# ScalarE's order of copies, activations and weight casts written out for the third block unit of each feed forward

**Profile.** One profiled execution on the slowest core, in us unless ns is written; L12 is line 12 of the kernel. 1 busy time (PEld: TensorE's weight loads), 2 busy tenths in 40 slices (PEclk: granted clock), 3 DMA queues, 4 the chain that ended last, 5 costly groups with the idle time before them and its releaser, 6 DMA issues. The chain is left out here.

```text
span 1294.8 us, 23950 instructions
## 1 busy us (share of the span) xinstructions
PE 1252.6 (97%) x9754; PEld 1203.5 (93%) x9754; DVE 885.6 (68%) x1362; ACT 583.3 (45%) x1050; POOL 149.8 (12%) x154
## 2 busy tenths in 40 slices
PE   7997989999999999999999999999999999999998
PEld 6986757999999999999999999999999999999998
DVE  5899674779847874786864444386798478747853
ACT  6432453245524653464434345642355246534542
POOL 3970000510000000002500000015100000000000
PEclk9999999999999999999999999999999999999999
DMA  7457010332232324232342122124523323242323
GB/s 186 118 72 148 18 56 1 99 115 81 81 116 77 104 74 122 82 99 68 86 131 66 52 68 64 56 66 115 147 71 91 112 77 104 76 126 82 98 69 100
DMA packets 235365, 115.69 MB, mean 89 GB/s; under 512 B 35124, under 2 KB 233224, under 8 KB 235224
## 3 DMA queue, kind: packets, MB, share of 16 engines
q1 hardware_dynamic: 232840, 113.46, 31.9%
q10 hardware_dynamic: 2416, 0.70, 0.4%
HBM read 107.77 MB, written 7.38 MB: 89 GB/s over the span
## 5 line engine op out<-in xcount | busy, mean ns | idle before, releaser
L2193 PE MATMUL ps<-ff_xh,ff_h 128*128 128x272 f32 x720 | 208.3, 289 | 3.6 <-ACT ff_a L2593 2.8
L2194 PE MATMUL ps<-ff_xl,ff_h 128*128 128x272 f32 x720 | 208.7, 290 | 0.0
L2195 PE MATMUL ps<-ff_xh,ff_l 128*128 128x272 f32 x720 | 207.7, 288 | 0.0
L2193 PEld LDWEIGHTS ps<-ff_xh,ff_h 128*128 128x128 f32 x720 | 135.7, 188 | 5.3 <-issue 3.9
L2195 PEld LDWEIGHTS ps<-ff_xh,ff_l 128*128 128x128 f32 x720 | 135.6, 188 | 0.0
L2194 PEld LDWEIGHTS ps<-ff_xl,ff_h 128*128 128x128 f32 x720 | 135.2, 188 | 0.0
L2090 DVE TENSOR_TENSOR wlo<-wraw,whi 128x1024 fp32r<-128x1024 f32 (+1 forms) x60 | 74.0, 1233 | 26.6 <-ACT whi L2085 26.2
L3006 PE MATMUL ps<-xh,whi 128*128 128x272 f32 x400 | 87.1, 299 | 0.0
L2085 ACT CAST whi<-wraw 128x1024 fp32r<-128x1024 f32 (+1 forms) x60 | 59.9, 998 | 60.0 <-PE ps L2195 59.4
L2193 PE MATMUL ps<-ff_xh,ff_tails 128*128 128x272 f32 x288 | 83.2, 289 | 0.0
L2194 PE MATMUL ps<-ff_xl,ff_tails 128*128 128x272 f32 x288 | 83.1, 289 | 0.0
(11 more groups left out here) (629 smaller groups left out, 3524.8 us busy)
## 6 DMA issues: line engine op xcount, KB each, us to landing
ff_raw<-in_w_up SPq DMA_DIRECT2D x72, 256.0 KB, 3.3
ff_raw<-in_w_gate SPq DMA_DIRECT2D x72, 256.0 KB, 4.2
wraw<-in_w_down SPq DMA_DIRECT2D x64, 256.0 KB, 3.0
wraw<-in_w_in_odd SPq DMA_DIRECT2D x48, 256.0 KB, 3.0
wraw<-in_w_down SPq DMA_DIRECT2D x32, 192.0 KB, 2.6
wraw<-in_w_in_even SPq DMA_DIRECT2D x20, 256.0 KB, 4.6
wraw<-in_w_gate SPq DMA_DIRECT2D x16, 256.0 KB, 3.1
wraw<-in_w_up SPq DMA_DIRECT2D x16, 256.0 KB, 3.1
```

Source lines behind the costliest of these rows:

```text
L2193: pe.matmul(out, hi, xh, start=first, stop=False, skip_group_check=onto)
L2194: pe.matmul(out, hi, xl, start=False, stop=False, skip_group_check=onto)
L2195: return pe.matmul(out, lo, xh, start=False, stop=last, skip_group_check=onto)
```

**Timings so far.**

- time, median of 3 runs: 1298.27 us (1297.93 to 1298.41)
- the profiled execution: its own time: 1296.65 us
- the profiled execution: span: 1294.8 us
- TensorE (PE) busy: 1252.6 us, 97% of the span
- VectorE (DVE) busy: 885.6 us, 68%
- ScalarE (ACT) busy: 583.3 us, 45%
- granted clock of TensorE, mean: 0.99

**Computes.**

```python
def swiglu(h, wg, wu, wd):
    return (jax.nn.silu(h @ wg) * (h @ wu)) @ wd
# for each of the two layers, for prompt and samples:
yp = yp + swiglu(rmsnorm(yp, norm_ffn[layer]), w_gate[layer], w_up[layer], w_down[layer])
ys = ys + swiglu(rmsnorm(ys, norm_ffn[layer]), w_gate[layer], w_up[layer], w_down[layer])
```

**Change tried.** In the written-out part of ScalarE's list, `copy_a1(2)` moves ahead of `silu_upper(1)`. The rest of unit 2 is written out as well, in an order of its own, and the loop starts at unit 3.

```diff
         high12(2)
         high31(2)
         high24(2)
+        copy_a1(2)
         silu_upper(1)
+        silu_lower(1)
+        high22(2)
+        copy_v(2)
+        hidden_high(PLAIN + 1)
+        high11(3)
+        high12(3)
+        copy_p5(2)
+        high31(3)
+        copy_u3(2)
+        high24(3)
+        silu_upper(2)
 
         for n, (a, b) in enumerate(SEGMENTS):
             u0, u1, q0 = max(a, PLAIN) - PLAIN, b - PLAIN, 2 * PLAIN + DC * n
-            for u in range(max(u0, 2), u1):
+            for u in range(max(u0, 3), u1):
                 more = u + 1 < u1
```

**Forecast.** The prediction took TensorE to set the time, idle in the units only for late copies. About 2.05 us a layer, 4.1 us over two, less 0.2 for unit 3, gave 3.9 us: 1294.4 us, range 1293.4 to 1296.0.

**After the run.** Change in run time: -0.26%.

With the change the kernel takes 1293.31 us, the median of 20 runs (1290.83 to 1300.59), against 1298.34 us (1294.55 to 1302.26) for the kernel before, measured beside it. The ratio is 0.9974, with a 95% interval of 0.9962 to 0.9986: faster by 3.4 us, between 1.8 and 4.9. The two medians lie further apart, 5.0 us; the ratio is taken over all runs, whose means lie 3.5 us apart.

What follows compares the result with a forecast made beforehand.

Steps and rivals of the forecast that it cites:

- TensorE sets the time there: Inside the units TensorE sets the time, idle only where a copy comes late: unit 2 of each layer.
- 1.89 us of gaps: Unit 2, each layer: 1.56 and 0.33 us lost before products 6 and 7, 1.89 us in a layer.
- the slow restarts: Unit 2: TensorE's slower restart behind each gap raises the loss from 1.89 to about 2.05 us a layer.
- The reserve for unit 3: Unit 3: `copy_a1` still stands behind `silu_upper(2)`, so product 6 may give some back; 0.1 us a layer taken off.
- the late `a1`: Unit 2: product 6 waits for `a1`; copying it in ScalarE's idle time ahead of `silu_upper(1)` removes 1.56 us.
- the late `v`: Unit 2: product 7 waits for `v`, 0.33 us lost; `copy_v(2)`, ahead of unit 3's casts, should be done well before.
- The strongest way to no gain: Unit 3: later casts hold up VectorE, `silu_upper(2)` slips some 1.5 us, the gap reappears; near 1297.3 us, no own chance given.

**Why the prediction was right in its sum and too narrow in its cause.**

The main cause: in unit 2 of each layer the copies that TensorE waits for stood behind casts and activations in ScalarE's single queue, and putting all of them ahead saves 2 us a layer. From the first matmul of unit 2 to the first down panel TensorE took 23.27 and 23.26 us before and 21.29 and 21.30 us after, 3.94 us less over two layers. The whole program became 3.4 us faster (1.8 to 4.9).

**What bounds the place.** The prediction said that TensorE sets the time there and is idle only where a copy comes late. That held in unit 2: without these waits, everything behind moved up with TensorE. It did not hold in unit 1, where the trace of before has a wait that is not for a copy: 0.46 us for the low part of a weight sum that VectorE makes (`low24`). In the profiled run after, the last matmul of the down panels began 4.3 us earlier (at 1284.20 us, before at 1288.51). Of that, 3.94 us lie in the two stretches, and nearly all of the rest at this wait in unit 1 (matmuls 0.74 us apart before, 0.39 after), which the change does not touch and which lay between 0.39 and 1.02 us in the six profiled runs. The end of the span came 0.8 us later behind that last matmul than before, so the span shrank by 3.5 us.

**The sum.** The prediction counted 1.89 us of gaps and 2.05 us with the slow restarts for each layer, took off 0.1 us for unit 3, and came to 3.9 us. Measured in the stretch: 3.94 us. The reserve for unit 3 was needed: `copy_a1` of unit 3 stands where it did, and product 6 there began 0.18 us behind its predecessor and the next matmul 0.20 us behind that, instead of twice 0.125 us, so 0.13 us are lost in the first layer and 0.12 in the second.

**The step that failed: which copy gives what.** The prediction told the loss as two gaps, 1.56 us for the late `a1` and 0.33 us for the late `v`, and added them up as if they were independent. It did count on `copy_v` moving as well, but it gave `a1` the whole of its gap and didn't speak of `p5`. The runs showed one wait that moves on. With `copy_a1(2)` alone ahead the kernel took 1296.85 us (0.8 us faster, 2.7 faster to 1.3 slower): the gap before product 6 had become one of 1.83 us before product 7, and the stretch was 23.29 us against 23.27 in the layer where the clock stayed up. With `a1` and `v` ahead and `p5` and `u3` not, it took 1298.92 us (0.1 us faster, 2.1 faster to 1.8 slower): the wait stood before product 3, 2.34 us long in the first layer and 1.82 in the second, whose stretch was 23.25 us against 23.26. With `v`, `p5` and `u3` ahead and `a1` not, the stretch shortened by 0.46 and 0.44 us, and the 1.42 us for `a1` stayed. The sum came out because the change moves every copy on which the wait was seen to move on. Taken gap by gap, the same numbers promise 3.1 us (twice 1.56) for moving `a1` alone, and that move shortened neither stretch. The rows of before had the answer; the timeline of ScalarE in the first layer, kernel before:

```profile
339.95 0.65 ACT L2626 CAST hx_b<-ff_up 128x544 fp32r<-128x544 f32 x1 [0.61 <-DVE ff_up L2382]
340.50 0.62 ACT L2555 CAST ff_h<-ff_raw 128x512 fp32r<-128x512 f32 x1
341.02 0.62 ACT L2561 CAST ff_tails<-ff_raw 128x512 fp32r<-128x512 f32 x1
341.55 1.05 ACT L2575 CAST ff_h<-ff_s 128x1024 fp32r<-128x1024 f32 x1
342.50 0.37 ACT L2599 COPY ff_v<-ps 128x272 f32<-128x272 f32 x1
```

`copy_v` started at 342.50 us, behind four casts without a break, the first of which had waited for VectorE. So an earlier product 6 could not bring it forward: it started 7.60 us behind the start of unit 2, and 7.61 us with `copy_a1` alone ahead.

The Trainium skill says it in general: "ScalarE/VectorE/GpSimdE queues are strict FIFO" (PSUM — Partial Sum Buffer, section Engine vs sequencer instructions). The traces agree: with `a1` alone ahead, `copy_v` ran behind the casts written ahead of it, and TensorE stood idle for it for 1.83 us.

**The other side.** The strongest way to no gain was that the later casts hold up VectorE and `silu_upper(2)` slips by 1.5 us. It didn't: it started 12.00 us behind the start of unit 2, before 11.99. The mechanism exists, though. With `a1` late and the copies ahead, it slipped to 13.19 us, and VectorE had waited 1.10 us for a late cast. No gap followed in unit 3; that TensorE's own lateness is the reason was not tried apart.

**What stays open.** The two measurements of the change, 3.4 us (1.8 to 4.9) and 6.2 us (3.8 to 8.6), scatter more than the stretches, which agree to 0.02 us. No run puts `copy_u3` back alone, so its share is not shown. Part of the scatter is seen outside the change: in one profiled run of the changed kernel TensorE needed 607.8 us from the first down panel of layer one to the first unit of layer two, in the other 603.3 us.

**What to carry to other kernels.**

When an engine waits for an operation that is late in another engine's in-order queue, list every operation of that queue on which the waiting engine depends in the next microseconds, and write down when each would run if only one were moved: here the gap went to the next of them each time, and the gain was whole only when the last had been placed. To weigh a change of a few microseconds in a program of over a thousand, measure the stretch between two markers on the bounding engine around the change; here it repeated to 0.02 us as long as the clock stayed at 1.00, where single runs of one kernel spread over almost 10 us.

**What the runs showed of the hardware.**

TensorE's clock fell right behind gaps as short as 1.82 and 2.34 us, in two cases of four. With `copy_a1` alone ahead, the second layer has a gap of 1.82 us; views ahead of it, of the gap with the restart at 990.74 us, and of what follows (busy times of PE, PEld, DVE, ACT and POOL, then the granted clock, DMA share and GB/s) read:

```profile
984.00:988.70 4.70, 4.70 (x40) 4.70 (x38) 4.70 (x8) 2.54 (x6) 0.00 (x0) 1.00 0.04 13
988.70:991.20 2.50, 0.68 (x5) 0.46 (x5) 2.41 (x7) 2.31 (x5) 0.00 (x0) 1.00 0.00 0
991.20:994.60 3.40, 3.40 (x17) 3.40 (x16) 3.40 (x5) 1.40 (x3) 0.00 (x0) 0.50 0.02 5
```

In the last row the granted clock is 0.50, the 1.2 GHz level, and the matmuls start 0.23 us apart instead of 0.125; behind it the clock is 1.00 again. The stretch took 24.76 us, in the other layer, where the same gap left the clock at 1.00, 23.29: 1.47 us more. With `a1` and `v` ahead it happened in the first layer, behind the gap of 2.34 us:

```profile
345.20:348.40 3.20, 3.20 (x16) 3.20 (x16) 2.51 (x4) 0.43 (x1) 0.00 (x0) 0.51 0.00 0
```

Of four gaps of about 2 us, two were followed by such a fall, and none of the gaps of 1.4 us in the profiled runs was. Between 210 and 1280 us the six profiled runs show only one other fall, the one below. So a gap that a half-done reorder makes longer can cost more than its own length; that the gap sets off the fall is argued from these rows and was not tried by itself. The Trainium skill tells of the clock that it is gated down to 1.2 GHz when TensorE has been idle and released by activity (TensorE: Matmul & The Clock Gate, section What's actually happening); these rows agree with the two levels, while the fall below comes without a gap ahead of it.

Not every fall follows a gap that the timeline shows. In the second profiled run of the changed kernel, in the mixer of the second layer, TensorE was recorded busy for 4.86 to 5.00 of every 5 us and the clock fell all the same:

```profile
820.00:825.00 5.00, 4.86 (x39) 4.41 (x37) 2.55 (x3) 4.94 (x8) 0.55 (x1) 1.00 0.00 0
825.00:830.00 5.00, 5.00 (x28) 4.50 (x27) 0.00 (x0) 2.88 (x5) 0.00 (x0) 0.67 0.42 118
830.00:835.00 5.00, 5.00 (x19) 3.88 (x20) 0.82 (x3) 0.74 (x3) 0.00 (x0) 0.50 0.00 0
835.00:840.00 5.00, 5.00 (x44) 4.65 (x43) 3.31 (x7) 4.25 (x5) 0.00 (x0) 0.80 0.21 59
```

In the first profiled run of the same kernel the clock was 1.00 all through this place. That is where the 4.5 us between the two runs (607.8 and 603.3 us) lie: from the matmuls of line 3249 to that of line 3280, TensorE took 844.49 - 823.49 = 21.00 us in the run with the fall and 840.97 - 824.47 = 16.50 us in the other. Both run small matmuls of 64 and 32 columns there among the wide ones. What set the fall off was not tried.
